# Sending the last two expert batches to the tokens by direct products, and gathering rows once batch 6 is stored

## The chip, the cores and the metric

The kernel runs on one core of one Trainium2 chip. TensorE (PE) multiplies, VectorE (DVE) and ScalarE (ACT) work on rows, GpSimd (POOL) does little arithmetic and issues indirect DMAs, SyncE (SP) issues most DMAs. They meet only through semaphores. The metric is the device time of one execution in microseconds; lower is better.

## The reference, cut to what matters

Two transformer layers over 384 tokens (128 context tokens and 256 latent ones, 1024 channels, float32). Each layer mixes the tokens (attention and a gated delta rule) and then runs a hierarchical mixture of 16 experts, of which each token uses two:

```python
def hier_moe(h, lw):
    ...
    e_w, e_idx = lax.top_k(ep, TOP_K)            # TOP_K = 2
    ...
    a = jnp.einsum("nd,edf->nef", t, lw["moe_w1"])
    b = jnp.einsum("nd,edf->nef", t, lw["moe_w3"])
    y = jnp.einsum("nef,efd->nd", jax.nn.silu(a) * b * gate[..., None], lw["moe_w2"])
...
    x = x + g2 * hier_moe(modulate(rms_norm(x, lw["norm2_g"]), sh2, sc2), lw)
```

Expert weights are 6 MB per expert (w1, w3, w2 of 2 MB each), so about 100 MB per layer have to be read.

## The kernel before

**Batches.** The tokens of each expert lie in strips of 32 slots. Four strips are a batch of 128 slots, and a layer has nine batches (`BATCHES`, numbers 0 to 8). Batch 8 holds the experts at places 14 and 15 of the order, batch 7 those at 12 and 13, batch 6 those at 10 and 11. Batch n has three products on PE, each in two halves of the weights: a (w1, into bank 2), b (w3, `second_product`, into bank 3) and y (w2, `results`, into banks 6 and 7). DVE's `product` multiplies silu(a) by b, PE's `h_cols` turns it, ACT copies it (`h_T`), and DVE's `result` multiplies y by the gate of the row into `y_e`, which has two buffers: odd batches write buffer 0 and even ones buffer 1. PE's order in the loop is: a of n (first half), `h_cols` of n-1, a of n (second half), y of n-1, b of n. After the loop it reads `most` (the fullest expert), branches over a long block for crowded experts, and runs `last_phases`: b of 8, `h_cols`, y of 8, and `direct`. Every engine has this branch.

**Weights.** SP loads half slabs of 1 MB into sixteen places (`PLACE`), in the order of use; each place is loaded again when the product that used it has ended. All DMAs of the core share 16 DMA engines.

**Back to the tokens.** ACT's `rows_out` stores `y_e` of batches 0 to 7 into `expert_dram`. When all eight are stored (`STORED`), POOL's `gather_rows` issues six indirect DMAs: for each tile of 128 tokens (three tiles) and each of the two choices, 128 rows of 4 KB. DVE's `other_rows` adds them to the residual `x`, weighted by `w_tok`. Batch 8 isn't stored. For it DVE builds `late_T`, which has a token's weight where its slot is in that batch, PE's `late_cols` turns it into `late_w`, and `direct` multiplies it with `y_e`: per tile and half of the channels one 128x128x512 product. DVE's `last_rows` adds these.

**Order on DVE at the end of a layer.** After `result` of batch 8 come, for layer 1: `other_rows` and `last_rows` of each tile, then SP's store of that tile to the output. At the border from layer 0 to layer 1 the same adds are mixed with `token_scale` and `modulated`, which make the input of the first product of layer 1.

## Time and profile before

| | us |
|---|---|
| median of 3 runs | 1218.31 |
| lowest, highest | 1216.5, 1219.31 |
| the profiled execution | 1220.88 |
| its span, first to last instruction | 1218.6 |

The profiled execution is 2.57 us above the median, and 2.28 us of its time lie outside its span. The page of the profile gives TensorE 1107.6 us of busy time (91%), VectorE 553.9 (45%), ScalarE 292.9 (24%), GpSimd 110.2 (9%). Busy shares are means over stages: what a change is worth is read in the stage that it touches. Engines in the rows: PE is a matmul, PEld its weight load, SPq and ACTq are DMA issues. A number in brackets at the end of a row is the idle time ahead of it, with what ended it. A float32 product shows as two matmul instructions. Layer 0's experts lie at about 387 to 620 us, layer 1's at about 977 to 1209 us.

### The profile page before, as it was taken

How to read it: one execution, taken by the hardware profiler on the slowest of the kernel's cores; microseconds unless marked ns; L12 is line 12 of the kernel's file. 1: busy time of each engine (PE TensorE's matmuls, PEld its weight loads, DVE VectorE, ACT ScalarE, POOL GpSimd, SP SyncE). 2: the span in 40 equal slices, each digit the busy share in tenths (PEclk: the TensorE clock that was granted, in tenths of full speed). 3: DMA queues.
4: the chain of work that ended last, by engine and by line, in shares of the span. 5: the costliest groups of instructions: out<-in, count | busy, mean ns of one | idle time of the engine just before them, and what ended most of it. 6: DMA issues, size and time to landing. Idle time of an engine off the chain costs nothing.

```text
span 1218.6 us, 18741 instructions
## 1 busy us (share of the span) xinstructions
PE 1107.6 (91%) x7521; PEld 545.0 (45%) x7521; DVE 553.9 (45%) x1414; ACT 292.9 (24%) x717; POOL 110.2 (9%) x126
## 2 busy tenths in 40 slices
PE   4899999898999998997789999979999999899775
PEld 1455554475566332332245655446755733233221
DVE  1246788366457211211162678936734742111124
ACT  0346522433222100010022672232331310010000
POOL 0011012410001000000101000331000100000001
PEclk9899999899998999999789999988999899999988
DMA  8572532866955999999954103385596399999995
GB/s 358 206 231 103 207 95 93 222 228 227 411 222 194 416 425 425 426 426 425 420 216 131 51 28 96 119 199 197 198 361 271 140 403 424 426 425 424 427 424 223
DMA packets 90794, 333.31 MB, mean 274 GB/s; under 512 B 29631, under 2 KB 32071, under 8 KB 59975
## 3 DMA queue, kind: packets, MB, share of 16 engines
q1 hardware_dynamic: 79911, 291.28, 61.0%
q0 software_dynamic: 7392, 23.93, 5.8%
q10 hardware_dynamic: 3392, 16.78, 3.4%
q8 instruction: 63, 1.03, 0.3%
q14 instruction: 36, 0.29, 0.1%
HBM read 314.40 MB, written 17.56 MB: 272 GB/s over the span
## 4 chain that ended last, share of the span: by engine, by line
PE 71%; DMA 12%; SPq 6%; DVE 5%; issue 3%; ACT 2%; DVEq 0%; ACTq 0%
PE bank L596 66%; DMA ring<-in_moe_w_dram 9%; SPq L1343 6%; PE bank L599 5%; DMA ring<-in_w_in_dram 2%; ACT arena L1516 2%; DVE small L2194 1%; DVE x L1876 1%; DVE ring L1876 1%; DVE arena L1868 1%; DVE x L1868 1%; DVE bank L1868 1%; DVE small L1876 0%; SPq L1397 0%; SPq L1432 0%
## 5 line engine op out<-in xcount | busy, mean ns | idle before, releaser
L596 PE MATMUL bank<-ring,arena 128*32 128x512 f32 (+1 forms) x2256 | 381.8, 587 | 8.7 <-DMA ring<-in_moe_w_dram 3.9
L596 PE MATMUL bank<-arena 128*32 128x512 f32 (+3 forms) x1616 | 315.1, 572 | 35.9 <-DMA ring<-in_moe_w_dram 13.5
L596 PE MATMUL bank<-ring,hT 128*128 128x512 f32 x576 | 257.9, 602 | 4.8 <-DMA ring<-in_w_in_dram 3.8
L1516 ACT ACTIVATE arena<-bank 128x512 f32<-128x512 f32 (+3 forms) x292 | 124.9, 468 | 567.7 <-PE bank L599 385.9
L596 PEld LDWEIGHTS bank<-ring,arena 128*32 128x32 f32 (+1 forms) x2256 | 108.4, 114 | 145.4 <-issue 145.1
L596 PEld LDWEIGHTS bank<-ring,hT 128*128 128x128 f32 x576 | 109.0, 194 | 131.0 <-issue 126.8
L596 PEld LDWEIGHTS bank<-arena 128*32 128x32 f32 (+2 forms) x1616 | 91.9, 124 | 164.3 <-issue 146.5
L596 PE MATMUL bank<-hT,ring 128*128 128x384 f32 x384 | 128.2, 488 | 0.0
L1868 DVE TENSOR_TENSOR arena<-bank,mrow 128x512 f32<-128x512 f32 x36 | 24.9, 692 | 223.5 <-PE bank L596 223.5
L596 PEld LDWEIGHTS bank<-hT,ring 128*128 128x128 f32 x384 | 71.2, 190 | 46.6 <-issue 1.3
L599 PE MATMUL bank<-const,arena 128*128 128x128 f32 x443 | 66.2, 283 | 18.5 <-DMA x<-in_x_prompt_dram 8.6
L1868 DVE TENSOR_TENSOR hT<-hT,bank 128x512 f32<-128x512 f32 x18 | 19.4, 1078 | 136.4 <-PE bank L596 136.4
L599 PEld LDWEIGHTS bank<-const,arena 128*128 128x128 f32 x443 | 51.2, 143 | 67.3 <-issue 56.5
L1876 DVE SCALAR_TENSOR_TENSOR arena<-arena,cols 128x388 f32<-128x388 f32 x96 | 65.2, 679 | 3.4
L596 PE MATMUL bank<-ring 32*32 32x32 f32 (+3 forms) x976 | 58.7, 246 | 3.6 <-DVE ring L1876 2.5
L596 PEld LDWEIGHTS bank<-ring 32*32 32x32 f32 (+2 forms) x976 | 51.4, 154 | 14.6 <-issue 8.3
L1868 DVE TENSOR_TENSOR ring<-ring 112x30 f32<-112x30 f32 (+14 forms) x120 | 50.4, 420 | 4.1
L1516 ACT ACT_TABLE_LOAD x38 | 48.8, 1283 | 14.0 <-DVE cols L1881 10.1
L596 PE MATMUL bank<-ring,silu_w 128*32 128x512 f32 x384 | 48.1, 624 | 3.2 <-DMA ring<-in_ada_w_dram 3.2
L1516 ACT ACTIVATE hT<-bank 128x512 f32<-128x512 f32 (+1 forms) x32 | 19.0, 592 | 126.7 <-PE bank L596 90.3
L1516 ACT ACTIVATE arena<-bank,small 128x128 f32<-128x128 f32 (+2 forms) x74 | 34.9, 509 | 36.8 <-DVE small L2194 34.2
L2719 POOL DMA_INDIRECT arena<-tok_dram,idx x16 | 15.6, 972 | 252.5 <-PE bank L599 106.4
(163 smaller groups left out, 857.5 us busy)
## 6 DMA issues: line engine op xcount, KB each, us to landing
ring<-in_moe_w_dram SPq DMA_DIRECT2D x120, 1024.0 KB, 24.0
arena<-in_moe_w_dram SPq DMA_DIRECT2D x72, 1024.0 KB, 26.7
ring<-in_ada_w_dram SPq DMA_DIRECT2D x20, 2048.0 KB, 8.7
ring<-in_w_in_dram SPq DMA_DIRECT2D x14, 2048.0 KB, 10.3
ring<-in_ada_w_dram ACTq DMA_DIRECT2D x4, 2048.0 KB, 9.9
ring<-in_w_out_dram SPq DMA_DIRECT2D x4, 2048.0 KB, 9.0
expert_dram<-arena ACTq DMA_DIRECT2D x16, 512.0 KB, 8.4
tok_dram<-arena POOLq DMA_DIRECT2D x6, 512.0 KB, 3.8
```

Source lines behind the costliest of these rows:

```text
L596: return nc.tensor.matmul(out, lhsT, rhs, start=start, stop=stop)
L599: return nc.tensor.transpose(out, src, ident[0:rows_, 0:rows_])
L1343: sp.dma_start(dst.rearrange("p (o k n) -> p o k n", o=1, k=src.shape[2]), src).then_inc(done, 16)
L1516: return nc.scalar.activation(out, in_, func, **kw)
L1868: return vec.tensor_tensor(out, a, b, op)
L1876: return vec.scalar_tensor_tensor(out, a, s, b, op0, op1)
L2194: vec.tensor_reduce(neg_max[:, t, h:h + 1], b[:, 0:LAT + PAST], AX, ALU.max, negate=True).then_inc(s_ready, 1)
L2719: pool.indirect_dma_start(out=x_e[:, c_ % 2, :], out_offset=None, in_=tok_dram, in_offset=bass.IndirectOffsetOnAxis(ap=idx[:, column(c_):c ...
```

## The change

Batch 7 is treated as batch 8 was. `LAST` and `STORED` move by one batch, so ACT no longer stores batch 7, the masks cover 256 slots, and there are two `late_T` and `late_w`, built one batch apart. The four direct products of batch 7 for tiles 0 and 1 stand ahead of b of batch 8 on PE, the two for tile 2 between `h_cols` and y of batch 8. DVE's `early_rows` adds them. POOL's gathers no longer wait for batch 7's store. Tile 2's rows go to the buffers of the odd batches' tokens (`x_e[:, 1]`, `xT_e[:, 1]`), once b of batch 7 has ended; those of tiles 0 and 1 go to two weight places, once a of batch 8 has ended. `other_rows` moves ahead of `result` of batch 8: for tile 2 ahead of `product`, for tiles 0 and 1 behind it.

```diff
-LAST = (BATCHES - 1) * P
-STORED = [(BATCHES - 1) // 2, BATCHES // 2]
+LAST = (BATCHES - 2) * P
+STORED = [sum((c + BATCHES) % 2 == b for c in range(BATCHES - 2)) for b in range(2)]
+EARLY_BANKS = [(0, 1), (5, 2), (0, 1)]
+ROW_ORDER = [2, 0, 1]
...
+                    def early_products(tiles):
+
+                        for t in tiles:
+                            for half in range(2):
+                                mm(bank[EARLY_BANKS[t][half]][:], late_w[0][:, t, :],
+                                   y_e[:, y_buffer(BATCHES - 2), half * 512:(half + 1) * 512]).then_inc(direct_full, 1)
+
                     def last_phases():
+                        pe.wait_ge(late_in, 2 * l + 2)
+                        pe.wait_ge(es["y"], 2 * (end - 1))
+                        early_products((0,))
+                        pe.wait_ge(es["silu"], end)
+                        early_products((1,))
                         second_product(end - 1)
                         h_cols(end - 1)
+                        pe.wait_ge(x_half, 2 * TILES * l + TILES + 1)
+                        early_products((2,))
                         results(end - 1)
+                        pe.wait_ge(x_half, 2 * TILES * (l + 1))
                         direct(direct_full)
...
-                        if n == first + 2:
-                            late_cols()
+                        if n in (first + 2, first + 3):
+                            late_cols(n - first - 2)
...
-                    if n_ > first:
+                    if first < n_ < end - 1:
                         rows_out(n_ - 1)
...
+            def early_rows(l, t):
+
+                for half in range(2):
+                    at = slice(half * 512, (half + 1) * 512)
+                    dve.wait_ge(direct_full, 4 * TILES * l + 2 * t + half + 1)
+                    ins = tt(x[:, t, at], bank[EARLY_BANKS[t][half]][:], x[:, t, at], ALU.add)
...
                 if l:
-                    other_rows(l - 1, 0)
                     last_rows(l - 1, 0, complete=True)
-                    last_rows(l - 1, 1)
+                    last_rows(l - 1, 1, complete=True)
                     token_scale(l, 1, 0)
-                    other_rows(l - 1, 1, complete=True)
+                    last_rows(l - 1, 2, complete=True)
                     modulated(1, 0)
                     token_scale(l, 1, 1)
-                    last_rows(l - 1, 2)
-                    other_rows(l - 1, 2, complete=True)
...
                 row_gates(BATCHES - 1)
+                early_rows(l, 0)
+                early_rows(l, 1)
...
                 with dve.If(top < CAP + 1):
+                    other_rows(l, ROW_ORDER[0])
                     product(es, end - 1)
+                    early_rows(l, 2)
+                    other_rows(l, ROW_ORDER[1])
+                    other_rows(l, ROW_ORDER[2])
                     result(es, end - 1, 1)
...
-                    for t in range(TILES):
+                    for t in ROW_ORDER:
+                        if t == ROW_ORDER[0]:
+                            pool.wait_ge(es["transposed"], 2 * (end - 1))
+                            pool.wait_ge(es["b_full"], 2 * (end - 1))
+                        elif t == ROW_ORDER[1]:
+                            pool.wait_ge(es["a_full"], 2 * end)
```

**PE behind the branch, layer 0.** Ahead of these rows stands y of batch 7. Bank 3 takes b of batch 8, and `moe_in7_0` and `moe_in5_1` are the two pieces of its weights. Before:

```order
L1223 TENSOR_LOAD most [waits counted]
L1224 COMPARE_AND_BRANCH
L596 MATMUL bank3<-arena 32x512 [waits moe_in7_0,moe_in5_1]
L596 MATMUL bank3<-arena 32x512
L596 MATMUL bank3<-ring,arena 32x512 x2
```

After:

```order
L1244 TENSOR_LOAD most [waits counted]
L1245 COMPARE_AND_BRANCH
L602 MATMUL bank0<-arena,hT 128x512 [waits moe_y,late_in]
L602 MATMUL bank1<-arena,hT 128x512
L602 MATMUL bank5<-arena,hT 128x512 [waits moe_silu]
L602 MATMUL bank2<-arena,hT 128x512
L602 MATMUL bank3<-arena 32x512 [waits moe_in7_0,moe_in5_1]
L602 MATMUL bank3<-arena 32x512
```

Four products of 128x128x512 now stand between the branch and b of batch 8; `moe_y` is the wait for DVE's `result` of batch 7.

**DVE behind its branch, layer 0.** The L1868 row on hT is `product` of batch 8, the row on arena its `result`, rows on x are adds to the residual. Before:

```order
L2608 COMPARE_AND_BRANCH
L1868 TENSOR_TENSOR hT<-hT,bank 128x128x4 [waits moe_hTp,moe_b_full,moe_silu]
L1868 TENSOR_TENSOR arena<-bank,mrow 128x512 [waits moe_y_stored1,moe_y_full] x2
L2608 UNCONDITIONAL_BRANCH
L1876 SCALAR_TENSOR_TENSOR x<-arena,small,x 128x1024 [waits y_in0]
L1876 SCALAR_TENSOR_TENSOR x<-arena,small,x 128x1024 [waits dve_step]
L1868 TENSOR_TENSOR x<-bank,x 128x512 [waits direct_full,dve_step]
```

After:

```order
L2653 COMPARE_AND_BRANCH
L1901 SCALAR_TENSOR_TENSOR x<-arena,small,x 128x1024 [waits y_in2]
L1901 SCALAR_TENSOR_TENSOR x<-arena,small,x 128x1024 [waits dve_step]
L1893 TENSOR_TENSOR hT<-hT,bank 128x128x4 [waits moe_b_full,moe_hTp,moe_silu,dve_step]
L1893 TENSOR_TENSOR x<-bank,x 128x512 [waits direct_full]
L1893 TENSOR_TENSOR x<-bank,x 128x512 [waits direct_full,dve_step]
L1901 SCALAR_TENSOR_TENSOR x<-arena,small,x 128x1024 [waits y_in0,x_half]
L1901 SCALAR_TENSOR_TENSOR x<-arena,small,x 128x1024 [waits dve_step]
L1901 SCALAR_TENSOR_TENSOR x<-ring,small,x 128x1024 [waits y_in1,dve_step]
L1901 SCALAR_TENSOR_TENSOR x<-ring,small,x 128x1024 [waits dve_step]
L1893 TENSOR_TENSOR arena<-bank,mrow 128x512 [waits moe_y_stored1,moe_y_full,dve_step]
L1893 TENSOR_TENSOR arena<-bank,mrow 128x512 [waits moe_y_stored1,moe_y_full]
```

The six adds of gathered rows moved from behind `result` to ahead of it, and two of them (tile 2) to ahead of `product`. Four adds of early products stand ahead of the branch, outside these rows.

**POOL's gathers, layer 0.** Each DMA row gathers 128 rows of 4 KB. Before:

```order
L2752 COMPARE_AND_BRANCH
L2727 DMA arena<-expert_dram,idx_row 128x1024 [waits moe_y_stored1,moe_y_stored0]
L2727 DMA arena<-expert_dram,idx_row 128x1024 x3
L2727 DMA ring<-expert_dram,idx_row 128x1024 x2
L2752 UNCONDITIONAL_BRANCH
```

After:

```order
L2805 COMPARE_AND_BRANCH
L2780 DMA arena<-expert_dram,idx_row 128x1024 [waits moe_transposed,moe_b_full,moe_y_stored1,moe_y_stored0]
L2780 DMA arena<-expert_dram,idx_row 128x1024
L2780 DMA arena<-expert_dram,idx_row 128x1024 [waits moe_a_full]
L2780 DMA arena<-expert_dram,idx_row 128x1024
L2780 DMA ring<-expert_dram,idx_row 128x1024 x2
L2805 UNCONDITIONAL_BRANCH
```

There are six gathers as before, now as two and four, with waits on PE's products in place of the wait for batch 7's store.

## Rows read from the trace of the kernel before

**Rows 1.** The page's first line.
```profile
span 1218.6 us, 18741 instructions
```
**Rows 2.** A stretch: length, busy (instructions) of PE, PEld, DVE, ACT, POOL; clock; DMA share; GB/s.
```profile
560.00:587.00 27.00, 20.01 (x176) 6.02 (x168) 3.58 (x4) 1.20 (x2) 0.00 (x0) 1.00 1.01 426
```
**Rows 3.** Timeline of PE, layer 0: start, length, operation, idle time ahead.
```profile
557.61 3.64 PE L596 MATMUL bank<-arena 128*32 128x512 f32 x32 [1.33 <-DMA arena<-in_moe_w_dram]
563.30 0.62 PE L596 MATMUL bank<-arena 128*32 128x512 f32 x2 [2.05 <-DMA ring<-in_moe_w_dram]
568.60 0.62 PE L596 MATMUL bank<-ring,arena 128*32 128x512 f32 x2 [1.66 <-issue]
573.47 0.63 PE L599 MATMUL bank<-const,hT 128*128 128x128 f32 x4 [1.23 <-issue]
578.59 3.64 PE L596 MATMUL bank<-ring,arena 128*32 128x512 f32 x32 [0.92 <-DMA ring<-in_moe_w_dram]
583.32 0.62 PE L596 MATMUL bank<-arena 128*32 128x512 f32 x2 [1.09 <-DMA ring<-in_moe_w_dram]
591.01 1.07 PE L596 MATMUL bank<-arena 128*32 128x512 f32 x2 [4.05 <-issue]
603.63 1.05 PE L599 MATMUL bank<-const,hT 128*128 128x128 f32 x4 [2.64 <-issue]
605.37 6.62 PE L596 MATMUL bank<-arena 128*32 128x512 f32 x34 [0.69 <-ACT arena L1516]
```
**Rows 4.** Timeline of PE, layer 1, in the same form.
```profile
1181.68 1.07 PE L596 MATMUL bank<-arena 128*32 128x512 f32 x2 [3.65 <-issue]
...
1203.24 5.42 PE L596 MATMUL bank<-arena,hT 128*128 128x512 f32 x12
```
**Rows 5.** Timeline of ACT and of PE: two stores, and arrivals behind the first.
```profile
458.59 0.34 ACTq L1821 DMA_DIRECT2D expert_dram<-arena  x1
...
460.37 1.07 PE L596 MATMUL bank<-arena 128*32 128x512 f32 x3 [2.56 <-DMA ring<-in_moe_w_dram]
466.50 0.63 PE L596 MATMUL bank<-arena 128*32 128x512 f32 x3 [0.81 <-DMA ring<-in_moe_w_dram]
...
557.06 0.34 ACTq L1821 DMA_DIRECT2D expert_dram<-arena  x1
```
**Rows 6.** Timeline of POOL, first and last gather; DMA view, time to landing.
```profile
596.89 0.94 POOL L2727 DMA_INDIRECT arena<-expert_dram,idx_row  x1 [93.92 <-DMA expert_dram<-arena]
...
603.11 0.94 POOL L2727 DMA_INDIRECT ring<-expert_dram,idx_row  x1 [0.30 <-issue]
...
ring<-expert_dram,idx_row POOLq DMA_INDIRECT x4, 9.9
```
**Rows 7.** The chain that ended last, around the branch of layer 0.
```profile
561.94 26.17 DMA ring<-in_moe_w_dram
588.12 2.89 issue
```
**Rows 8.** Timeline of DVE, end of layer 1.
```profile
1192.15 1.03 DVE L1868 TENSOR_TENSOR hT<-hT,bank 128x512 f32<-128x512 f32 x1 [11.26 <-PE bank L596]
1201.67 0.69 DVE L1868 TENSOR_TENSOR arena<-bank,mrow 128x512 f32<-128x512 f32 x1 [8.49 <-PE bank L596]
...
1204.00 2.60 DVE L1876 SCALAR_TENSOR_TENSOR x<-arena,small,x 128x1024 f32<-128x1024 f32 x2
...
1214.31 1.29 DVE L1868 TENSOR_TENSOR x<-bank,x 128x512 f32<-128x512 f32 x2
```
**Rows 9.** Timeline of DVE and PE at the border of the layers.
```profile
618.32 2.48 DVE L1868 TENSOR_TENSOR x<-bank,x 128x512 f32<-128x512 f32 x4
...
623.00 2.60 DVE L1876 SCALAR_TENSOR_TENSOR x<-arena,small,x 128x1024 f32<-128x1024 f32 x2
625.52 1.36 DVE L1873 TENSOR_SCALAR hT<-bank,mod 128x128 f32<-128x128 f32 x4
...
626.98 5.69 PE L596 MATMUL bank<-ring,hT 128*128 128x512 f32 x8 [1.01 <-issue]
```

More of the change, by code:

```diff
@@ L285, in program @@
     PHASES, LOADS, PLACE, TURN, HELD = expert_plan()
-    kept = [PLACE[p, m, half] for p in set(holders(BATCHES - 1)) for m in (1, 2) for half in range(2)]
-    ROW_PIECES = [i for s in (5, 2) for i in (2 * MOE_SLOTS.index(s), 2 * MOE_SLOTS.index(s) + 1) if i not in kept][:TILES]
-    assert len(ROW_PIECES) == TILES
+    kept = [PLACE[p, m, half] for n, ms in ((BATCHES - 2, (2,)), (BATCHES - 1, (1, 2)))
+            for p in set(holders(n)) for m in ms for half in range(2)]
+    ROW_PIECES = [i for s in (5, 3) for i in (2 * MOE_SLOTS.index(s), 2 * MOE_SLOTS.index(s) + 1) if i not in kept][:2]
+    assert len(ROW_PIECES) == 2
     ctx = ExitStack()
@@ L396, in program @@
         late_T = hT_flat[:, 0:768].rearrange("p (t c n) -> p t c n", t=TILES, c=2)
-        late_w = hT_flat[:, 768:1152].rearrange("p (t n) -> p t n", t=TILES)
+        late_T = [late_T, hT_flat[:, 1152:1920].rearrange("p (t c n) -> p t c n", t=TILES, c=2)]
+        late_w = [hT_flat[:, a:a + TOK].rearrange("p (t n) -> p t n", t=TILES) for a in (768, 0)]
         slot5, slot6 = take(SLAB, 0), take(SLAB)
@@ L1228, in run_batches, with late_cols @@
                         last_phases()
-                def late_cols():
-                    pe.wait_ge(late_ready, l + 1)
+                def late_cols(i):
+                    pe.wait_ge(late_ready, 2 * l + i + 1)
+                    if i:
+                        pe.wait_ge(late_in, 2 * l + 1)
                     for t in range(TILES):
                         for c_ in range(2):
-                            last = mm(bank[5][:, t * P:(t + 1) * P], late_T[:, t, c_, :], ident, c_ == 0, c_ == 1)
+                            last = mm(bank[5][:, t * P:(t + 1) * P], late_T[i][:, t, c_, :], ident, c_ == 0, c_ == 1)
                     last.then_inc(late_full, 1)
@@ L1258, in direct @@
                         for t in range(TILES):
-                            mm(direct_banks[l, t][half][:], late_w[:, t, :],
+                            mm(direct_banks[l, t][half][:], late_w[1][:, t, :],
                                y_e[:, 1, half * 512:(half + 1) * 512]).then_inc(done, 1)
@@ L1405, in _ @@
                     if l and i == len(AHEAD):
-                        sp.wait_ge(y_in[TILES - 1], 32 * l)
+                        for t in range(TILES):
+                            sp.wait_ge(y_in[t], 32 * l)
                         sp.wait_ge(es["y"], 2 * BATCHES * l)
@@ L1485, in _ @@
                                 sp.sem_inc(s["go"])
-                    sp.dma_start(expert_dram[LAST:LAST + P, :], y_e[:, 0, :]).then_inc(s["y_stored"][0], 16)
+                    for row in (LAST, LAST + P):
+                        sp.dma_start(expert_dram[row:row + P, :], y_e[:, 0, :]).then_inc(s["y_stored"][0], 16)
                     if l + 1 < DEPTH:
@@ L1831, in _ @@
                         tokens_T(es, n_ + 1, (n_ + 1 - first) % 2, n_ < 1)
[L1832 removed]
+                    if first < n_ < end - 1:
                         rows_out(n_ - 1)
[L1834 to L1836 removed]
+                    if n_ in (first + 2, first + 3):
+                        i = n_ - first - 2
+                        act.wait_ge(late_full, 2 * l + i + 1)
+                        f(late_w[i], bank[5][:, 0:TOK].rearrange("p (t n) -> p t n", t=TILES)).then_inc(late_in, 1)
                 h_T(es, end - 1)
@@ L2567, in _, with late_rows @@
                 dve.wait_ge(es["transposed"], 2 * l * BATCHES + 2)
-                for t in range(TILES):
-                    for c_ in range(2):
-                        ins = ts(late_T[:, t, c_, :], tab("slot"), late_at[:, t, c_:c_ + 1], w_tok[:, t, c_:c_ + 1],
-                                 ALU.is_equal, ALU.mult)
-                ins.then_inc(late_ready, 1)
-                dve.wait_ge(late_ready, l + 1)
+                def late_rows(i):
+                    for t in range(TILES):
+                        for c_ in range(2):
+                            ins = ts(late_T[i][:, t, c_, :], tab("slot"), late_at[:, t, c_:c_ + 1], w_late[:, t, c_:c_ + 1],
+                                     ALU.is_equal, ALU.mult)
+                    ins.then_inc(late_ready, 1)
+                    dve.wait_ge(late_ready, 2 * l + i + 1)
+                link(vec.tensor_copy(w_late, w_tok))
+                late_rows(0)
                 link(ts(late, late_at, 0.0, op0=ALU.is_lt))
-                link(stt(late, late_at, float(P), late, ALU.is_ge, ALU.add))
+                link(stt(late, late_at, float(2 * P), late, ALU.is_ge, ALU.add))
                 link(tt(w_tok, w_tok, late))
@@ L2590, in _ @@
                         take_ranked(3)
+                    if n_ == first + 1:
+                        link(ts(late_at, late_at, -float(P), op0=ALU.add))
+                        late_rows(1)
                 row_gates(BATCHES - 1)
+                early_rows(l, 0)
+                early_rows(l, 1)
+                before_branch = dict(n.seen)
                 top = dve.value_load(most[0:1, 0:1])
@@ L2723, in gather_rows @@
                 def gather_rows(rows_):
-                    for t in range(TILES):
+                    for t in ROW_ORDER:
+                        if t == ROW_ORDER[0]:
[3 more added lines that the diff above has]
+                            pool.wait_ge(es["a_full"], 2 * end)
                         for c_, dst in enumerate((y_first, y_second)):
```

35 lines of the change are left out of this document (18 added, 17 removed).

## The prediction

> **What bounds the kernel now.** First the page's opening line: the span is 1218.6 us [rows 1], and the profiled execution took 1220.88, so the sums below are made against 1220.88 and carried over to the median of 1218.31. Then a stretch of layer 0's experts: the DMA engines are full (share 1.01, 426 GB/s) while PE works 20.0 of 27 us [rows 2]. PE's timeline says the same at each half product: it takes 3.64 us and PE then waits for weights. The starts at 568.60, 573.47, 578.59 and 583.32 lie 4.91 us apart on average [rows 3]; two half slabs (2.10 MB) at 426 GB/s take 4.92. Up to the second half of y of batch 7, at 583.32, the arrival of weights sets PE's time, and nothing is left over between arrival and use.
>
> Behind it comes another bound. PE idles 4.05 us in layer 0 and 3.65 in layer 1 before b of batch 8 [rows 3, 4]. The chain shows the weights of that product landing at 588.12, issued 26.17 earlier, and then 2.89 us in which PE waits for nothing visible [rows 7]. So the gap is the load of `most` and the branch over the crowded block. From there on the chain is PE and DVE: b of 8, `product`, `h_cols`, y of 8, the direct products, DVE's adds, the output.
>
> **Term 1: the gathers come among the weights.** They used to start at 596.89, the last at 603.11 with 9.9 us to landing [rows 6]: behind the last arrival for which PE waits. Now the two of tile 2 start when b of batch 7 ends, about 566.9 (563.30 + 3.64), and the four of tiles 0 and 1 when a of batch 8 ends, about 577.7 (578.59 - 0.92) [rows 3]. Each is 0.52 MB, 1.23 us at 426 GB/s. What such a transfer does here is on record: behind the store issued at 557.06 [rows 5] the next two starts are 5.69 and 5.30 apart (557.61, 563.30, 568.60) [rows 3], together 10.99 instead of 9.84, so 1.15 us later; behind the one of 458.59 the step is 6.13 instead of 4.92 [rows 5]. The delay adds up one for one.
> - Tile 2: two gathers, 2.4 us, all inside the 11.7 us until the first half of y of batch 7 (578.59).
> - Tiles 0 and 1: a of 8 ends about 1.2 later than before, so they are issued from 579 to 584, and the last pair of weights that matters would land at 585.7 (583.32 + 2.4). Below, none of their 4.9 us lies ahead of it; above, all. Six gathers moved 3.15 MB between 596.89 and 613.0, 195 GB/s, some 46% of the DMA rate, with weights in the other queue. At such a share the pair lands near 589.5: I take 3.8.
>
> Together 6.2 per layer (2.4 to 7.3). The Trainium skill, "DMA: Bandwidth & Descriptors", section on queues, rings and completion order, says that each DMA engine goes round its queues packet by packet. The row's 46% agrees; equal halves from 581 on would land the pair at 590.4, 0.9 later in each layer, and the sum would be 1.8 us higher.
>
> **Term 2: the clock.** PE's wait ahead of the last half of y of 7 grows from 1.09 to about 4.9 us. A wait of 2.05 left matmul rows at 0.62 us [rows 3]; after one of 2.56 they took 1.07, which is the lower of the two clocks (1.2 instead of 2.4 GHz), and the half product lasted 5.32 (460.37 to 466.50 less 0.81) [rows 5] instead of 3.64, 1.7 more. After 4.05 b of 8 lasted 9.98 (591.01 to 603.63 less 2.64) instead of 7.28, 2.7 more [rows 3]. Bounds 0 and 2.7; I take 1.7, the smaller of the two seen.
>
> **Term 3: four products ahead of b of 8.** Six direct products, twelve instructions, took 5.42 [rows 4], so 0.90 each and 3.6 for four. They start when the branch has ended; `y_e` of batch 7 and its `late_w` are ready long before. The weights of b of 8 aren't what PE waits for (588.12, and at most 7.4 later with all gathers ahead, against 598.9 for PE). The stretch at the low clock behind the branch was there before (it is the 2.7 of term 2) and is filled otherwise now, so the work added costs its price at the full clock: 3.6. Below, 0.3 if the gap were an arrival (rival B); above, 7.2 if all four came on top at the low clock, which I leave to the tail.
>
> **Term 4: two products behind `h_cols`.** 1.8, of which ACT's copy of h covers the 0.69 us that PE idles there [rows 3]: take 0.9, since layer 1 idles somewhat longer; 0.9 to 2.9 at the low clock.
>
> **Term 5: DVE, at nothing.** Ahead of `product` of 8 it now has two adds behind the last early product (0.65 each, half of 1.29 [rows 8]), then its own branch, then two row adds of 2.60 together. With a branch as long as PE's that is 0.65 + 4.05 + 2.6 = 7.3 after the early products; b of 8 takes 7.28 at the full clock and more at the lower one (`product` began 10.5 us behind b's start in layer 1, 1181.68 [rows 4] to 1192.15 [rows 8]). The cover is PE's b; without it each us counts. Behind `product` (1192.15) stand one pair of adds and four row adds, 6.5 us beside PE's turning and y, which let `result` begin 8.5 us later (1193.18 to 1201.67 [rows 8]), now near 10. Hidden, bounds 0 and 2 per layer. The Trainium skill, "Runtime: NRT & Kernel Launch", section on instruction fetch mechanics, says that a taken branch to a page that isn't loaded waits for a fetch by DMA. PE's gap agrees; for DVE no row here shows the price, because its branch lay under a wait of 11.26.
>
> **Term 6: the end of layer 1.** Direct products ended at 1208.66 (1203.24 + 5.42) [rows 4], DVE's last add at 1215.60 [rows 8]: the row adds, three times 2.60, made up the rest. Now only plain adds follow: 1208.66 + 0.1 + 0.65 = 1209.4, 6.2 less. Three stores of 0.52 MB then crowd (1.23 each): I take -6.0 (-4.5 to -6.2).
>
> **Term 7: the border.** DVE loses 2.60 between the scale and `modulated` (623.00, 625.52), which PE's first product of layer 1 follows at 626.98 [rows 9]. It still waits for the direct products of both halves (its four plain adds are 618.32, 2.48 [rows 9]) and for ACT's squares. -1.2 (0 to -2.6).
>
> **At nothing:** the second `late_cols` (twelve small instructions; four cost 0.63 at 573.47 [rows 3], so under 2 us) and DVE's six mask rows (0.34 each, from 1.36 for four [rows 9]) fall in batches 1 to 3; PE's later waits for weights [rows 3] take up such a shift, and without them it would be 2 us per layer. Batch 7's store goes: 1.2 us of DMA time behind 587, for which nobody waits.
>
> **Sum.** Per layer 6.2 + 1.7 + 3.6 + 0.9 = 12.4, twice 24.8, less 6.0 and 1.2: +17.6. 1220.88 becomes 1238.5, the median about 1236. By its bounds (6.9 to 16.5 per layer, less 8.8 or 4.5) this case would be 1223 to 1247; the ends need all terms at one side, so its own range is 1226 to 1243.
>
> **Rivals.**
> - **A, the gathers don't hold the weights up** (not slower). Place: the arrival of the pair at 583.32. If the gathers are served behind the weights already queued, terms 1 and 2 are 0: 2 x 4.5 - 7.2 = +1.8, 1220. It decides when the two terms are under 0.3 us per layer. For it: the weights were queued 26 us ahead [rows 7]. Against it: the stores pushed arrivals one for one [rows 5].
> - **B, the gap at the branch is an arrival.** Then the four products run inside it: 3.3 less per layer, +11, 1229. For it: an arrival at 588.12 inside the gap. Against it: 2.89 us between that arrival and PE's start [rows 7].
> - **C, A and B together:** 1.8 - 6.6 = -4.8, 1213.5.
> - **D, DVE is late for `product`:** its branch costs 2 us more than PE's, +4, 1240.
> - **E, the gathers still come late,** because POOL's new waits pass no earlier: DVE would stall ahead of `product`. They need only landings at about 602 and more, 24 us after a of 8 ends; hardly possible.
>
> **How the numbers follow.** Chances: main 0.66, A 0.13, B 0.06, C 0.09, D and E 0.06. A measurement of this kernel tells about 0.2%, 2.4 us, from no change. Faster by more: C and a part of A, 0.12. Within 0.2%: the rest near A, 0.07. Slower: 0.81. The range from 1220 to 1243 leaves out C, half of A and the upper tail, 0.2 in all.
>
> **What would show it.** The two gathers of tile 2 near 567 and the four of the others from 579; PE's second half of y of 7 some 6 us later relative to a of 8, with a wait of 4 to 5 us and rows of 1.07 behind it; four 128x128x512 products behind a gap of about 4 us, b of 8 12 us later than before; `product` on DVE right behind b; the last add within 1 us of the last direct product. The prediction is wrong if y of 7 comes at its old pace, or if b of 8 starts at once behind the early products within the old gap.

## The result, and the profile after

The changed kernel takes 1231.08 us (median of 4 runs, 1230.89 to 1234.64), the kernel before 1218.81: 1.0110 of it, with an interval from 1.0085 to 1.0134. Measured once more, in another job, it was 1.0127 (1.0085 to 1.0169). So it is slower by some 12 to 15 us, where 1236 against 1218 was forecast, +17.6. The profiled execution of after took 1230.89 us, that of before 1220.88. One execution in all the runs of this document, 3968 us in the variant with tile 2's products behind y of 8, was in a slow state and is in no ratio.

In after, the stretch that answers to [rows 3] reads thus on PE (start, length, what it does; in brackets the idle time ahead):

```profile
span 1229.1 us, 18884 instructions
```

```profile
560.63 3.64 PE L602 MATMUL bank<-arena 128*32 128x512 f32 x32 [1.31 <-DMA arena<-in_moe_w_dram]
566.36 0.62 PE L602 MATMUL bank<-arena 128*32 128x512 f32 x2 [2.10 <-DMA ring<-in_moe_w_dram]
...
576.51 0.63 PE L605 MATMUL bank<-const,hT 128*128 128x128 f32 x4 [1.23 <-issue]
...
583.80 5.34 PE L602 MATMUL bank<-ring,arena 128*32 128x512 f32 x32 [3.09 <-DMA ring<-in_moe_w_dram]
590.52 0.62 PE L602 MATMUL bank<-arena 128*32 128x512 f32 x2 [1.38 <-DMA ring<-in_moe_w_dram]
...
598.18 5.07 PE L602 MATMUL bank<-arena,hT 128*128 128x512 f32 x8 [4.02 <-issue]
603.18 1.05 PE L602 MATMUL bank<-arena 128*32 128x512 f32 x4
...
614.13 0.66 PE L605 MATMUL bank<-const,hT 128*128 128x128 f32 x4 [3.42 <-DVE hT L1893]
614.62 3.57 PE L602 MATMUL bank<-arena,hT 128*128 128x512 f32 x4
618.12 4.06 PE L602 MATMUL bank<-arena 128*32 128x512 f32 x34
```

The second half of b of batch 7 starts at 566.36, 3.06 later than in [rows 3] for reasons ahead of the change. `h_cols` inside a of 8 (576.51) still has that offset, 3.04. The first half of y of 7 (583.80) is 5.21 later than before, the second (590.52) 7.20. So 4.14 us are lost between b and y of batch 7. Then PE idles 4.02 at its branch as before, four early products stand behind it, and b of 8 starts at 603.18.

POOL's gathers of the same stretch (start, length of the issue), which stood at 596.89 and later in [rows 6]:

```profile
572.54 1.04 POOL L2780 DMA_INDIRECT arena<-expert_dram,idx_row  x1 [64.89 <-PE bank L602]
573.89 1.71 POOL L2780 DMA_INDIRECT arena<-expert_dram,idx_row  x1 [0.30 <-issue]
581.01 0.94 POOL L2780 DMA_INDIRECT arena<-expert_dram,idx_row  x1 [5.42 <-PE bank L602]
...
584.74 0.94 POOL L2780 DMA_INDIRECT ring<-expert_dram,idx_row  x1 [0.30 <-issue]
```

DVE behind the early products, layer 0 and then layer 1:

```profile
603.36 0.69 DVE L1893 TENSOR_TENSOR x<-bank,x 128x512 f32<-128x512 f32 x1 [0.17 <-PE bank L602]
610.41 2.60 DVE L1901 SCALAR_TENSOR_TENSOR x<-arena,small,x 128x1024 f32<-128x1024 f32 x2 [6.36 <-issue]
613.05 1.02 DVE L1893 TENSOR_TENSOR hT<-hT,bank 128x512 f32<-128x512 f32 x1
```

```profile
1195.67 0.69 DVE L1893 TENSOR_TENSOR x<-bank,x 128x512 f32<-128x512 f32 x1 [0.52 <-PE bank L602]
1202.27 2.61 DVE L1901 SCALAR_TENSOR_TENSOR x<-arena,small,x 128x1024 f32<-128x1024 f32 x2 [5.91 <-issue]
1204.91 1.03 DVE L1893 TENSOR_TENSOR hT<-hT,bank 128x512 f32<-128x512 f32 x1
```

Between the adds and the first row add DVE idles 6.36 and 5.91 us, waiting for nothing that the profile shows; its branch stands there, and the third experiment shows that the gap is the branch. b of 8 ended at 610.71 and 1202.57, so `product` starts 2.34 us behind it, against 1.56 and 0.56 before (b had ended at 600.99 and 1191.59; layer 1's `product` is in [rows 8], this is layer 0's):

```profile
602.55 1.02 DVE L1868 TENSOR_TENSOR hT<-hT,bank 128x512 f32<-128x512 f32 x1 [12.73 <-PE bank L596]
```

The end of layer 1, on PE and DVE, which answers to [rows 4] and [rows 8]:

```profile
1218.19 5.42 PE L602 MATMUL bank<-arena,hT 128*128 128x512 f32 x12
```

```profile
1221.93 3.08 DVE L1893 TENSOR_TENSOR x<-bank,x 128x512 f32<-128x512 f32 x5 [1.88 <-PE bank L602]
```

The last add ends at 1225.01, 6.82 behind the start of the direct products, instead of 12.36. The span ends 10.9 behind that start instead of 15.4, because the last of three stores that now crowd lands 4.1 us behind the last add instead of 3.0.

The account, in us later than before:

| stretch | layer 0 | layer 1 |
|---|---|---|
| up to y of 7 (gathers) | +4.1 | +4.2 |
| y of 7 to the end of b of 8 | +2.5 | +4.1 |
| b of 8 to `product` | +0.8 | +1.8 |
| `product` to the direct products | -0.3 | +2.2 |
| from there to the border, or the end | -1.5 | -4.45 |

That is +13.5. Ahead of 542 us after is 3.1 later, and between the border and layer 1's last batches it regains about 6; the sum is the +10.5 of the spans. Of the 3.1, 2.5 stand already at 393 us, ahead of the first expert batch, and the 6 are regained before layer 1's first expert batch, at stretches that the change doesn't touch. Inside the experts one thing moves with the change: the second `late_cols` takes 1.60 us on PE (473.11), and in both layers `product` of batch 4 comes 24.17 us behind that of batch 3 instead of 22.50. The waits for weights take it up again by b of batch 7, as the prediction had it.

### The profile page after: what moved, and what is told of

Same layout as the page of the kernel before. It is cut to its first block, busy times and chain, and to the rows that moved or that the text cites. A ratio compares the mean times of both kernels' runs of the same rounds, so it can differ in the third digit from the quotient of the medians.

```text
span 1229.1 us, 18884 instructions
## 1 busy us (share of the span) xinstructions
PE 1123.6 (91%) x7569; PEld 553.7 (45%) x7569; DVE 566.8 (46%) x1442; ACT 292.7 (24%) x719; POOL 111.8 (9%) x126
## 4 chain that ended last, share of the span: by engine, by line
PE 71%; DMA 12%; SPq 5%; DVE 5%; issue 3%; ACT 2%; DVEq 0%; ACTq 0%
PE bank L602 67%; DMA ring<-in_moe_w_dram 10%; PE bank L605 5%; SPq L1365 5%; DMA ring<-in_w_in_dram 2%; ACT arena L1540 2%; DVE small L2224 1%; DVE ring L1901 1%; DVE arena L1893 1%; DVE x L1893 1%; DVE bank L1893 1%; DVE x L1901 0%; DVE small L1901 0%; DVE hT L1893 0%; SPq L1419 0%
## 5 line engine op out<-in xcount | busy, mean ns | idle before, releaser
L602 PE MATMUL bank<-arena 128*32 128x512 f32 (+3 forms) x1616 | 308.5, 560 | 25.8 <-DMA ring<-in_moe_w_dram 13.9
L605 PE MATMUL bank<-const,arena 128*128 128x128 f32 x443 | 65.9, 283 | 20.1 <-DMA x<-in_x_prompt_dram 8.5
```

Of the source, the lines that this page charges most:

```text
L602: return nc.tensor.matmul(out, lhsT, rhs, start=start, stop=stop)
L605: return nc.tensor.transpose(out, src, ident[0:rows_, 0:rows_])
```

## The experiments

All ratios are to the kernel before on the same chip.

**The changed kernel again**, no edit.

> The changed kernel once more, nothing edited, so that the next three runs have it and the kernel before on one chip. Expected: 1.010 of the kernel before (1.008 to 1.013), about 12 us more. In its trace the same parts as in the first one: y of batch 7 ends 22.4 us behind DVE's product of batch 7 instead of 19.9, DVE's product of batch 8 begins 2.3 us behind the end of b of 8, and the last add lies 6.8 us behind the start of the last direct products. If the parts move between executions of one kernel by more than 1 us, the local account of the other runs is worth less than I take it to be.

1.0127 (1.0085 to 1.0169). Its trace has y of 7 end 23.9 us behind `product` of 7 (22.4 in the first), `product` of 8 2.5 behind b of 8, the last add 6.82 behind the start of the direct products. So these three parts repeat within 1.5 us. Not all do: the early products of tiles 0 and 1 took 6.28 us in layer 0 instead of 5.07, and the stretch from `product` of 7 to the border, or the end, is 4.5 us longer in both layers together.

**Gathers held.** POOL also waits for y of batch 7 to have ended.

```diff
                             pool.wait_ge(es["b_full"], 2 * (end - 1))
+                            pool.wait_ge(es["y_full"], 3 * (end - 1))
```

> The changed kernel with one more wait: the row gathers start only when y of batch 7 has ended on PE. Theory (the gathers take DMA time ahead of the weights of batches 7 and 8, one for one): in both layers the last half of y of batch 7 comes 4.1 to 4.2 us earlier against b of batch 7, the matmul rows of the first half of y of 7 are back at 0.60 to 0.63 us, and the time falls by 6 to 8 us, to about 1223 to 1225. The rows of tile 2 should land some 11 us after their issue, before b of batch 8 has ended. Rival A (the gathers cost nothing; the lateness of y of 7 has another cause): y of 7 keeps its distance to b of 7 and the time stays at 1231. Second rival: held back, the gathers land too late for VectorE's row adds, and product or result of batch 8 wait for them: the gain ahead of the branch is lost again behind it.

1.0081 (1.0055 to 1.0107). PE's waits for y of batch 7:

```profile
578.68 3.64 PE L602 MATMUL bank<-ring,arena 128*32 128x512 f32 x32 [0.89 <-DMA ring<-in_moe_w_dram]
583.44 0.62 PE L602 MATMUL bank<-arena 128*32 128x512 f32 x2 [1.12 <-DMA ring<-in_moe_w_dram]
```

They are back at those of [rows 3] (0.92 and 1.09), where after has 3.09 and 1.38. y of 7 ends 18.2 us behind `product` of 7 in layer 0 and 20.1 in layer 1, 4.2 and 2.4 less than in after. The 2.4 has another start in it: in after b of 7 ran partly at the lower clock, which delayed `product` of 7. Counted as the expectation did, from the start of the second half of b of 7 to that of y of 7, it is 20.0 and 20.2 us, against 24.2 and 24.3 in after and 20.0 and 20.1 before. So the waits that grew are the gathers', and rival A is out. In the time less came back than the 6 to 8 us expected: 3.5 us against the first ratio of the changed kernel, 5.6 against the second.

**How the gathers share.** The queues in two stretches: after at 576 to 590, then before at 604 to 612 (q0 the gathers; q1 SP's queue, which carries expert weights in the first and layer 1's input weights in the second; packets, MB, share of the 16 engines):

```profile
q1 hardware_dynamic: 572, 4.15, 70.3%
q0 software_dynamic: 473, 1.74, 30.5%
```

```profile
q0 software_dynamic: 580, 2.11, 64.5%
q1 hardware_dynamic: 576, 1.20, 38.5%
```

Later in after, at 591 to 600, where gathers are queued all the time beside expert weights:

```profile
q1 hardware_dynamic: 348, 2.55, 67.4%
q0 software_dynamic: 344, 1.24, 33.9%
```

The packet counts are equal where both queues are busy all the time (580 to 576, 348 to 344), and the rate is shared by packet size: a gather's packet is 4096 B (3.6 KB on average with the few small ones), a packet of expert weights 8192 B (7.3 KB), one of layer 1's input weights 2048 B (2.1 KB). Against expert weights gathers get a third, against input weights two thirds. The Trainium skill, "DMA: Bandwidth & Descriptors", section on queues, rings and completion order, says that an engine goes round its queues packet by packet; the equal counts agree, and here that rule makes unequal shares. 1.74 MB at 425 GB/s is 4.1 us, the delay of y of 7: what the gathers move ahead of those weights comes on top, one for one.

**Narrow early products.** All six are 8 columns wide, so the rest of batch 7's part in the result is left out.

```diff
-                                mm(bank[EARLY_BANKS[t][half]][:], late_w[0][:, t, :],
-                                   y_e[:, y_buffer(BATCHES - 2), half * 512:(half + 1) * 512])...
+                                mm(bank[EARLY_BANKS[t][half]][:, 0:8], late_w[0][:, t, :],
+                                   y_e[:, y_buffer(BATCHES - 2), half * 512:half * 512 + 8])...
```

> The changed kernel with its six early products of batch 7 per layer cut from 512 to 8 columns; the rest of batch 7's contribution is left out, and all waits and adds stay. It prices the products by themselves. Theory (they cost their full-clock price on PE, 0.9 us each, less what lay under idle time): 5.4 us less PE work per layer, of which about 4.5 come back per layer, so 7 to 9 us in all, to about 1223. Rival B (they run inside the idle time at the branch and behind h_cols): under 2 us. Third possibility: VectorE's branch of about 6 us and its row adds become the limit of product of batch 8, and less than half of the price comes back: 3 to 5 us.

1.0095 (1.0059 to 1.0131): 2 to 4 us less than the changed kernel, nearest to the third outcome, where 7 to 9 were expected. PE behind the branch, layer 1:

```profile
1191.57 1.84 PE L602 MATMUL bank<-arena,hT 128*128 128x8 f32 x8 [3.98 <-issue]
1193.34 1.07 PE L602 MATMUL bank<-arena 128*32 128x512 f32 x2
...
1195.90 0.91 PE L602 MATMUL bank<-arena 128*32 128x512 f32 x2
```

b of 8 starts 4.8 us earlier after the branch, and its first rows are at the lower clock again (1.07; granted clock 0.50 in the products ahead of it). It lasts 8.6 us instead of 7.1, 1.5 more, so the four wide products cost 3.3 us there, near the 3.6 forecast. From the branch's end to `product` of 8 it is 3.8 us less than in after in layer 1, and 0.7 more in layer 0, where b also has a gap of 2.58 us that no wait explains (more on such a gap below). Wide products cost less than their own length, because without them b itself runs at the lower clock: it lasted 9.98 and 9.91 us before, 7.5 and 7.1 in after.

**DVE's branch ahead of the early adds.**

```diff
                 row_gates(BATCHES - 1)
-                early_rows(l, 0)
-                early_rows(l, 1)
                 before_branch = dict(n.seen)
                 top = dve.value_load(most[0:1, 0:1])
...
                 with dve.If(top < CAP + 1):
+                    early_rows(l, 0)
+                    early_rows(l, 1)
                     other_rows(l, ROW_ORDER[0])
```

> The changed kernel with VectorE's load of the fullest expert and its branch moved ahead of the adds of the early products of tiles 0 and 1 (the adds stand inside both branches). Theory (product of batch 8 is late by 0.8 us in layer 0 and 1.8 in layer 1 because VectorE's branch of about 6 us, which used to lie under a wait of 11 us, now lies behind those adds): product starts within 0.6 us of the end of b of 8 in both layers and the time falls by 2 to 3.5 us, to about 1228. Rival (product is late for the gathered rows of tile 2 or for PE): product keeps its distance and the time stays within 1 us.

1.0094 (1.0067 to 1.0121). DVE in layer 0:

```profile
599.04 2.87 DVE L1893 TENSOR_TENSOR x<-bank,x 128x512 f32<-128x512 f32 x4 [6.07 <-issue]
601.94 2.61 DVE L1901 SCALAR_TENSOR_TENSOR x<-arena,small,x 128x1024 f32<-128x1024 f32 x2
608.17 1.03 DVE L1893 TENSOR_TENSOR hT<-hT,bank 128x512 f32<-128x512 f32 x1 [3.62 <-PE bank L602]
```

The 6.07 us gap has moved ahead of the adds, where DVE would wait for PE anyway. `product` now waits for PE, 3.62 us, and begins 0.24 behind b of 8 in both layers instead of 2.34. So the gap is the branch, and what it holds up is `product`: rival D's mechanism. In the time this gave 1.9 us against the first ratio of the changed kernel, 4.0 against the second; 2 to 3.5 were expected. The Trainium skill, "Runtime: NRT & Kernel Launch", section on instruction fetch mechanics, lets a taken branch to a page that isn't loaded wait for a fetch; the gap that goes along with the branch agrees.

**Both together.** Gathers held and DVE's branch early.

> The changed kernel with two of its costs taken away together: the six gathers wait for y of batch 7 to have ended, and DVE loads the count and branches ahead of the first adds instead of behind them. If the two costs are separate and add up, the time lies about 2 x 2 (held gathers) + 2 x 2.5 (DVE's branch) = 9 us below the changed kernel of the same job, 1.002 to 1.004 of the kernel before, and what is left is the early direct products. If DVE's branch is only what stands behind a bound that the gathers set, the second edit adds nothing to the first and the time stays at 1.007 to 1.008. A third outcome is that held gathers land too late for DVE's first row adds ahead of product of 8 now that DVE is there earlier; then DVE waits for the rows of tile 2 and the product of 8 is later than with the early branch alone.

1.0024 (0.9998 to 1.005), against 1.0127 for the changed kernel in the same job. The third outcome is there too: DVE waits for the rows of tile 2, in layer 1 so long that `product` is 1.7 late.

```profile
1189.73 2.60 DVE L1901 SCALAR_TENSOR_TENSOR x<-arena,small,x 128x1024 f32<-128x1024 f32 x2 [3.12 <-DMA arena<-expert_dram,idx_row]
1192.37 1.03 DVE L1893 TENSOR_TENSOR hT<-hT,bank 128x512 f32<-128x512 f32 x1
```

The two edits together give back about 12 of the 15 us. Alone they gave 3.5 and 1.9 us by the first ratio of the changed kernel, 5.6 and 4.0 by the second, so 5 to 10 together; whether they simply add up, the intervals don't tell.

**Row adds alone.** The kernel before, with the row adds of tiles 0 and 1 between `product` and `result` of batch 8, and those of tile 2 right behind `result`.

```diff
                 with dve.If(top < CAP + 1):
                     product(es, end - 1)
+                    other_rows(l, 0)
+                    other_rows(l, 1)
                     result(es, end - 1, 1)
```

> The kernel before, with batch 7 stored and gathered as ever and no early products, and only VectorE's order changed: the adds of the gathered rows of tiles 0 and 1 stand between product and result of batch 8, that of tile 2 right behind result, ahead of the direct products' adds. Theory (the gain of the change lies only in getting the row adds off the end of the layer, 4.4 us at the end of layer 1 and about 1.5 at the border, and VectorE has 8 us of idle time between product and result, by when the rows of tiles 0 and 1 have landed): 4 to 6.5 us faster than the kernel before, about 1213 to 1214.5. Rival (the gathers land too late, so that result of batch 8 waits for them): no gain, or slower by some us.

1.0011 (0.9993 to 1.0029), not the 4 to 6.5 us gained that were expected. The last instruction came 10.24 us behind the start of the direct products instead of 15.4, but in layer 0 DVE stood at the rows, and PE's direct products behind it:

```profile
606.65 1.03 DVE L1868 TENSOR_TENSOR hT<-hT,bank 128x512 f32<-128x512 f32 x1 [10.06 <-PE bank L596]
614.59 2.60 DVE L1876 SCALAR_TENSOR_TENSOR x<-arena,small,x 128x1024 f32<-128x1024 f32 x2 [6.92 <-DMA arena<-expert_dram,idx_row]
618.64 2.60 DVE L1876 SCALAR_TENSOR_TENSOR x<-arena,small,x 128x1024 f32<-128x1024 f32 x2 [1.45 <-DMA arena<-expert_dram,idx_row]
```

```profile
622.12 7.09 PE L596 MATMUL bank<-arena,hT 128*128 128x512 f32 x12 [5.97 <-DVE arena L1868]
```

Rows that have to wait for batch 7's store (first gather at 603.75) are there 10.8 us later, and tile 1's only at 618.64, 2.5 us behind the end of y of 8. In layer 1 they were there in time: the adds began at 1199.84 and `result` waited for PE alone, so the shorter end was had there, 5.1 us. So the order of the adds alone gains at the end of layer 1 and makes PE wait in layer 0, and in the time nothing is left; the same order in layer 1 only was not run.

**PE's branch early, in the kernel before.**

```diff
-                    for n in range(first, end):
+                    def first_phases(n):
...
+                    for n in range(first, end - 1):
+                        first_phases(n)
                     pe.wait_ge(counted, l + 1)
                     top = pe.value_load(most[0:1, 0:1])
...
                     with pe.If(top < CAP + 1):
+                        first_phases(end - 1)
                         last_phases()
```

> The kernel before with one edit: PE reads the count and branches ahead of a of batch 8 instead of ahead of b of batch 8, so that a of 8 and y of 7 stand inside the branch. If the 4.05 and 3.65 us that PE idles at its branch are the branch's own price, they now lie ahead of a half product for which PE waits 1.7 us anyway, and the 1.2 us waits of the next three half products take up the rest; b of 8 then starts at the arrival of its weights, 1.2 us behind y of 7 instead of 4.05, and at the full clock (7.3 us instead of 9.9), so 3 to 5 us less per layer, 6 to 10 us in all, 0.992 to 0.995. If the gap is an arrival (the weights of b of 8), nothing changes: 0.999 to 1.001, with a gap of 3 to 4 us at the same place. If the branch costs more with the longer block behind it or the weights behind it are asked for later, it is slower.

> The kernel before with PE's branch ahead of a of batch 8, once more, as the mark for the next three runs on the same chip. Its first measurement gave 0.9956 (0.9923 to 0.9988). Expected again 0.994 to 0.998, with the wait for weights ahead of the second half of y of batch 8 (2.36 us the first time) that shows that arrivals set the time there again.

0.9956 (0.9923 to 0.9988), and the second time 0.9992 (0.9971 to 1.0012), both short of what was expected. PE in layer 0 of the first:

```profile
573.81 0.62 PE L596 MATMUL bank<-ring,arena 128*32 128x512 f32 x2 [2.75 <-issue]
...
590.60 0.62 PE L596 MATMUL bank<-arena 128*32 128x512 f32 x2 [0.93 <-DMA ring<-in_moe_w_dram]
595.98 3.64 PE L596 MATMUL bank<-ring,arena 128*32 128x512 f32 x32 [1.73 <-DMA ring<-in_moe_w_dram]
...
602.16 3.64 PE L596 MATMUL bank<-arena 128*32 128x512 f32 x32 [0.69 <-ACT arena L1520]
608.15 0.62 PE L596 MATMUL bank<-arena 128*32 128x512 f32 x2 [2.36 <-DMA ring<-in_moe_w_dram]
```

The gap ahead of b of 8 is gone (0.93, an arrival), so rival B is out: the 4.05 of [rows 3] is the branch. But behind it both halves of b and the second half of y of 8 wait for weights: the arrivals take over as the bound, and cap what the branch gives. The second trace shows this in part: the second half of b waits in both layers again (1.55 and 1.95), but the 2.36 ahead of the second half of y did not come back (nothing in layer 0, 0.41 in layer 1). Whether this kernel beats the kernel before at all stays open: the first interval lies below 1, the second has 1 inside.

**The change with all branches early.** Held gathers, PE's branch as above, DVE's ahead of `result` of batch 7, and the early products between the halves of b of 8.

```diff
                         for half in range(2):
                             w = batch_pieces(l, end - 1 - first, 1, half)
                             up(bank[3], ...)
+                            if not half:
+                                early_products((0,))
+                                early_products((1,))
```

> The changed kernel with the gathers held until y of batch 7 has ended, PE's branch ahead of a of batch 8, DVE's branch ahead of the result of batch 7, and the four early direct products between the two halves of b of batch 8. If the price of the change was made up of the gathers' share of the DMA rate, the two branches and 3.6 us of products that nothing hid, then here only some 1.2 to 3.6 us per layer of products are left against 6 us gained at the end and at the border: 0.991 to 0.997, below the kernel before, and within 3 us of the kernel before with PE's early branch alone. If early products have a price wherever they stand, it lies 4 to 8 us above that one. If DVE becomes the bound (it has four adds and two row adds ahead of product of 8), product of 8 begins over 1 us behind the end of b of 8.

1.0070 (1.0045 to 1.0096): the expectation was wrong. DVE in layer 0:

```profile
611.24 2.60 DVE L1908 SCALAR_TENSOR_TENSOR x<-arena,small,x 128x1024 f32<-128x1024 f32 x2 [5.51 <-DMA arena<-expert_dram,idx_row]
613.87 1.03 DVE L1900 TENSOR_TENSOR hT<-hT,bank 128x512 f32<-128x512 f32 x1
```

PE was faster, b of 8 ended at 608.49, and `product` came 5.4 us behind it: DVE stood at tile 2's rows, whose first gather was issued at 598.71. I had left out that the gathers' landing is a second edge, and that the faster PE is, the nearer it is. The early products, with no gap ahead of them here, took 3.70 us for four.

In layer 0 PE also stopped a second time behind its branch, 13 matmuls into a of 8:

```profile
577.13 0.62 PE L602 MATMUL bank<-ring,arena 128*32 128x512 f32 x2 [2.59 <-issue]
...
582.37 0.62 PE L602 MATMUL bank<-arena 128*32 128x512 f32 x2 [3.33 <-issue]
```

The DMA view between 579.5 and 580.5 has one packet of a queue that carries instructions:

```profile
q8 instruction: 1, 0.02, 5.9%
```

Such a packet of 16384 B starts at 574.40 and at 579.96, 2.7 and 2.4 us ahead of PE's two restarts. One stands in the same way in the 4.05 of before (588.30), in the 4.02 of after (595.43), and in the gap of 2.58 of the narrow products (601.31, 2.4 ahead of the restart). Such packets also come where PE doesn't stop (594.04 in before), so they don't prove the cause by themselves, but these gaps go together with the loading of instructions, and a branch can cost PE such a gap twice: the variants below have the second one in layer 0 too (3.33, 1.86 and 1.93).

**Rows of tile 2 behind `product`.**

```diff
-                    other_rows(l, ROW_ORDER[0])
                     product(es, end - 1)
                     early_rows(l, 2)
+                    other_rows(l, ROW_ORDER[0])
```

> As the changed kernel with held gathers and all branches early, but DVE adds the gathered rows of tile 2 behind product of batch 8 instead of ahead of it. In that run product of 8 began 5.4 us (layer 0) and 4.9 us (layer 1) behind the end of b of 8, because DVE stood at the row adds of tile 2 until the rows landed, 12.5 us after the first gather was issued. If that is the whole of its loss, product begins 0.2 us behind b here, and the time falls by about 10 us, to 0.998 to 1.002 of the kernel before. If the rows of all tiles land too late for the place between product and result as well, result of 8 waits instead and only part of it comes back (1.002 to 1.006). If it is the early products and not the rows, nothing comes back (1.007).

1.0039 (1.0015 to 1.0062): some 4 of the 10 us hoped for. `product` begins 0.2 us behind b of 8, and the wait has gone to `result`, which the last rows hold up:

```profile
617.05 2.60 DVE L1908 SCALAR_TENSOR_TENSOR x<-ring,small,x 128x1024 f32<-128x1024 f32 x2 [2.00 <-DMA ring<-expert_dram,idx_row]
619.69 1.29 DVE L1900 TENSOR_TENSOR arena<-bank,mrow 128x512 f32<-128x512 f32 x2
```

**Tile 2's products behind y of 8,** with free banks for them.

```diff
-                        early_products((2,))
                         results(end - 1)
+                        early_products((2,))
                         direct(direct_full)
```

> As the run with the rows of tile 2 behind product, and the two early direct products of tile 2 stand behind y of batch 8 instead of ahead of it, in the 2 us in which PE waits for DVE's result of 8. If these products cost PE time where they stand, 1 to 1.8 us per layer come back: 2 to 4 us, 0.995 to 1.000 of the kernel before. If result of 8 is held by DVE's row adds and not by y of 8, nothing changes.

1.0056 (1.0027 to 1.0086), not better: `result` of 8 still starts behind the rows (620.43 in layer 0), and the products moved only into its wait. DVE's adds of these products moved behind `result` with them.

**The same with the gathers as the change has them.** The wait for y of 7 is taken out again.

> As the run with the products of tile 2 behind y of 8, with the gathers released as in the changed kernel, at b of 7 and a of 8, among the weights of y of batch 7 and b of batch 8. If gathers among the weights cost what they move (1.7 MB at 425 GB/s ahead of the last pair for y of 7), y of 7 ends 4 us later in each layer and, as PE goes straight on here, the whole tail with it: 6 to 8 us above the run with held gathers. If the arrivals of b and y of 8 set the end anyway, which the gathers delay in both orders alike, the two runs are within 2 us of each other.

1.0040 (1.0022 to 1.0058), against 1.0056 with held gathers. The rows are there when DVE wants them, and PE waits for weights instead:

```profile
593.05 0.62 PE L603 MATMUL bank<-arena 128*32 128x512 f32 x2 [2.58 <-DMA ring<-in_moe_w_dram]
596.62 3.70 PE L603 MATMUL bank<-arena,hT 128*128 128x512 f32 x8
```

Early gathers delay weights, late gathers delay DVE; here the two prices are equal within the intervals.

**All traces beside the measured times.** The sum of both layers from `product` of 7 to layer 1's first product, or to the last instruction:

| kernel | sum, us | ratio measured |
|---|---|---|
| before | 120.5 | 1 |
| after; again | 130.5; 135.0 | 1.0110; 1.0127 |
| gathers held | 123.6 | 1.0081 |
| narrow products | 128.4 | 1.0095 |
| DVE's branch early | 120.6 | 1.0094 |
| both | 117.2 | 1.0024 |
| row adds alone | 116.8 | 1.0011 |
| PE's branch early; again | 108.5; 109.9 | 0.9956; 0.9992 |
| all early | 122.6 | 1.0070 |
| rows behind `product` | 119.6 | 1.0039 |
| tile 2 behind y | 121.5 | 1.0056 |
| gathers as changed | 116.8 | 1.0040 |

In the main order and size go together. DVE's branch early doesn't fit: its sum is lower than that of three variants with lower ratios, and the two traces of the changed kernel differ by 4.5 us, so differences of that size between single traces tell little. By the other rows the trace of before seems to lie some 5 to 8 us too high in its own, an estimate from this table: it is one execution, 1220.88 us, while the kernel before had medians of 1213.3 to 1218.8 in the four jobs. Part of that may be its b of 8 at the lower clock, 9.98 and 9.91 us: with the row adds alone, where PE's code is that of before, b took 8.90 and 8.77. So differences to that trace, the +13.5 above among them, are less sure than those between variants of the change.

## Why the prediction was right, and where it missed

It said slower, by the weights held up, the early products and the branch, with a smaller gain at the end. That held, and 1231 lies in the range. By its terms:

- **Term 1**, 6.2 per layer: right in kind, measured 4.1 and 4.2. Tile 2's gathers cost 2.15 (583.80 less 578.59, less the offset of 3.06), where 2.4 was taken. Those of tiles 0 and 1 cost 2.0, where 3.8 was taken. The step that failed is the share of 46%: it is a mean over a stretch in whose first 4 us no gather moved yet, and in which from 604 on the other queue carried small packets (64.5% for the gathers there). Beside expert weights gathers get 30 to 34%. The half share that the prediction worked out beside it (590.4) is further off still.
- **Term 2**, 1.7: measured 0. In the first trace a half product did run at the lower clock, 5.34 us instead of 3.64, but it was the first half of y of 7, and its 1.7 lay under the arrival for which the second half waited 1.38 more, where 4.9 was forecast. The long wait that was expected ahead of the last half came ahead of the first. In the second trace of the changed kernel the two waits were 2.77 and 2.59, and both halves took 3.64.
- **Term 3**, 3.6: measured 2.5 and 4.1 with b's own clock in it. The mechanism isn't plain addition: products of 5.0 and 6.6 us stand ahead of b (partly at the lower clock), and b is 2.5 and 2.8 us shorter. Against the b of 8.90 and 8.77 it would be 1.4 and 1.7. The narrow products give 3.3 for the four in layer 1, so the price of 3.6 is borne out there.
- **Term 4**, 0.9: -0.3 and +2.2. In both layers the two products ran 3.6 us at the lower clock (1.88 with DVE's branch early), but in layer 0 y of 8 behind them was 2.6 shorter (7.07 instead of 9.63). The 2.2 lies within the bounds, the -0.3 below them.
- **Term 5**, nothing: missed. `product` was 0.8 and 1.8 late, since DVE's branch takes 5.9 to 6.4 us, not PE's 4.0. That is rival D's mechanism, at two thirds of its price; the bounds of 0 to 2 held it, but they are not in the 6.9 to 16.5 that the prediction adds up per layer.
- **Term 6**, -6.0: measured -4.45, just outside its bounds. DVE's last add came 5.5 earlier behind the direct products, of 6.2 forecast; the last of the crowding stores landed 1.1 us later behind it.
- **Term 7**, -1.2: measured -1.5.

The terms gave +17.6, the same stretches show +13.5, the medians differ by 12.3 and the executions by 10.0. The largest part of the miss is terms 1 and 2, 3.7 us per layer too much, of which term 5 takes back 1.3 and term 6 1.5 in all. So part of the closeness is luck: terms that were too large and one that was put at nothing offset each other. Rivals A, B and C are out by the held gathers and PE's early branch. E, gathers too late, didn't occur in the change, but did in the variants where the gathers were held and DVE or PE was faster.

## What to carry to other kernels

A transfer that starts earlier isn't free because its issuer was idle: ask what it shares the DMA engines with, and take the share from the packet sizes of the two queues, not from a stretch with another partner. Work that is hoisted ahead of an engine's branch puts the branch's whole price behind it, so load and branch while the engine waits anyway. When a bound is moved by some us, look up which arrival or row comes next: in most of these variants it took back half or more of what the edit gave.

## What the runs showed of the hardware

- Two busy DMA queues moved equal numbers of packets: 348 to 344 and 580 to 576, so a queue with 4 KB packets got a third beside 8 KB ones and two thirds beside 2 KB ones.
- The same branch over the crowded block costs PE 3.65 to 4.32 us and DVE 5.9 to 6.5, if nothing hides it. In PE's gaps a packet of 16384 B of the queue `instruction` starts 2.3 to 3.2 us ahead of the restart.
- Behind PE's gap at the branch (3.65 to 4.32 us) some work ran at the lower clock in every trace: b of 8 in the kernel before (granted clock 0.50 from 591.01 to 596.10, 1.00 behind it), narrow early products and then b, or wide early products, behind which b was 2.5 to 2.8 us shorter. Shorter gaps did both: 3.09 us left 5.34 for the half product behind it, 2.77 left 3.64.
